# Gates of a conditioned decoder trunk spread by DMA instead of by matmul

## The edit

Each gate is turned by one transpose of `gate_col` into 16 rows of 128, copied by ScalarE, stored to DRAM as one row of 2048, and loaded from there into `gate` on all partitions by a broadcasting DMA; both DMAs are issued by SyncE between the loads of the weight stream, at tile 33 and at the MLP's tile 23. `c` is loaded as two rows on one partition and spread by four matmuls, with the Silu applied on the way out of PSUM, instead of by a broadcasting DMA. The halves of `gate` (slots 9 and 10) join the ring of the pieces after the first 64 until tile 31. Eight pieces are summed in the second norm of layer 0 instead of in the attention. Tile 12 of the stream is loaded after sum 60.

```diff
 UNSPLIT = half_of(T_Q0[0])
-RAW_AFTER = {1: 6, 2: 8, 3: 14}
+RAW_AFTER = {1: 6, 2: 8, 3: 14, 12: 60}
 HALVES = half_of(TILES)
...
-SPREAD_AT = (30, 31, 33, 34) + tuple(T_MLP + 12 + 4 * i for i in range(4))
+GATE_AT = (33, T_MLP + 23)
...
      (27, MID, "cmp scores 0"), (29, MID, "cmp scores 1")]
-    + [(SPREAD_AT[n], MID, f"gate {n}") for n in range(8)])
+    + [(GATE_AT[n], MID, f"gate {n}") for n in range(2)])
 A_USE = ordered(
...
 ATT_SPLIT = [t for t in range(10, T_MLP) if t not in DIRECT]
-ROOM = ({10: 3, 11: 3, 12: 3, 15: 5, 17: 4, 19: 5, 21: 2, 23: 1, 24: 2, 25: 3, 26: 2, 27: 1, 28: 2, 29: 3, 30: 3,
-         31: 4, 33: 4, 34: 4, 35: 2, 36: 3, 38: 3, 39: 4, 40: 2, 41: 3, 42: 2, 43: 3, 44: 2}
-        | {t: 3 for t in range(45, T_MLP)},
+ROOM = ({10: 3, 11: 2, 12: 4, 15: 5, 17: 4, 19: 5, 21: 2, 23: 1, 24: 2, 25: 3, 26: 2, 27: 1, 28: 2, 29: 3, 30: 3,
+         31: 4, 33: 3, 34: 3, 35: 2, 36: 2, 38: 2, 39: 3, 40: 1, 41: 2, 42: 1, 43: 3, 44: 2}
+        | {t: 3 for t in range(45, T_MLP - 1)} | {t: 2 for t in range(T_MLP, T_MLP + 4)},
         {10: 1, 11: 1, 12: 3, 15: 3, 17: 3, 19: 3, 21: 1, 23: 1, 24: 2, 25: 2, 26: 1, 27: 2, 28: 3, 29: 3, 30: 3})
...
 ADA_SUMS = ada_schedule()
-RING, X_RING, LATE_RING = (0, 1, 2), (0, 1, 2, 11, 12, 13, 14), (3, 4, 5, 7, 0, 1, 2, 6, 8)
-X_FROM, X_TO, LATE_FROM = 12, 33, 45
+RING, LATE_RING = (0, 1, 2), (3, 4, 5, 7, 0, 1, 2, 6, 8)
+FIRST_RING = (0, 1, 2, 9, 10)
+X_RING = FIRST_RING + (11, 12, 13, 14)
+X_FROM, X_TO, LATE_FROM = 12, 31, 45
-    if layer == 0 and X_FROM <= t <= X_TO:
-        return X_RING
+    if layer == 0 and t <= X_TO:
+        return FIRST_RING if t < X_FROM else X_RING
     return LATE_RING if layer == 0 and t >= LATE_FROM else RING
...
         cond_ready = count("cond_ready")
+        c_landed, ones_ready, c_spread = count("c_landed"), count("ones_ready"), count("c_spread")
         ada_summed = count("ada_summed")
-        scale_ready, diag_ready = count("scale_ready"), count("diag_ready")
+        scale_ready = count("scale_ready")
+        gate_stored, gate_landed = count("gate_stored"), count("gate_landed")
         blocks_ready = count("blocks_ready", 2)
...
-        def gate_turn(layer, n):
...
-            return GATE_GROUPS.index((layer, (G1, G2)[n // 4], n % 4 * 4, 4))
+        gate_part = (bufb[0:KT, 0, 0:P], pooledT[0:KT, 0, 0:P])
...
+        def gate_last(layer, n):
...
+            return max(q for q, h in enumerate(ADA) if (h.layer, h.vec) == (layer, (G1, G2)[n]))
...
+            def spread_gate(layer, n):
+                i = 2 * layer + n
+                sp.wait_ge(bank_m.free.sem, layer * len(M_USE) + M_USE[f"gate {n}"] + 2)
+                sp.dma_start(gate_row[i].rearrange("(f c) -> f c", f=KT), gate_part[n]).then_inc(gate_stored.sem, 16)
+                if i == 0:
+                    sp.wait_ge(ada_summed.sem, X_LAST + 1)
+                else:
...
+                    sp.wait_ge(x_updated.sem, x_updated.start + x_updated.per_layer * layer + (16 if n else 0))
+                sp.wait_ge(gate_stored.sem, 16 * (i + 1))
+                sp.dma_start(gate[:], gate_row[i:i + 1].partition_broadcast(P)).then_inc(gate_landed.sem, 16)
...
             for n in range(4):
...
                         load(layer * TILES + d + 4)
+                    if t in GATE_AT:
+                        spread_gate(layer, GATE_AT.index(t))
             rows = out.rearrange("(q p) d -> p q d", p=P)
...
             here = Place()
-            for q in range(FIRST_HALVES, FIRST_HALVES + ADA_RING):
+            for q in range(FIRST_HALVES, FIRST_HALVES + len(FIRST_RING)):
                 load_ada(q)
...
-            def spread(t):
...
-                if t not in SPREAD_AT:
+            def gate_turn(t):
...
+                if t not in GATE_AT:
                     return
-                n = SPREAD_AT.index(t)
-                pe.wait_ge(diag_ready.sem, gate_turn(here.layer, n) + 1)
+                n = GATE_AT.index(t)
+                pe.wait_ge(ada_summed.sem, gate_last(here.layer, n) + 1)
                 pe.wait_ge(bank_m.free.sem, bank_m.free.at(here, M_USE[f"gate {n}"]))
-                pe.matmul(bank_m.tile[:], ones, gate[:, n % 4 * 512:(n % 4 + 1) * 512], start=True, stop=True)\
-                    .then_inc(bank_m.full.sem, 1)
+                pe.transpose(bank_m.tile[0:KT, 0:P], gate_col[:], ident).then_inc(bank_m.full.sem, 1)
...
                         pooled(i)
-                spread(t)
+                gate_turn(t)
...
                         turn(k)
-                    spread(t0 + here.value(m, 0, PART_TILES))
+                    gate_turn(t0 + here.value(m, 0, PART_TILES))
...
                 pe.sem_inc(raw_free[s].sem, T_Q0[0] // 4)
+            pe.wait_ge(ones_ready.sem, 1)
+            pe.wait_ge(c_landed.sem, 32)
+            for i in range(4):
+                pe.matmul(ps[i][:], pooledT[0:1, 0, 0:P], (bufa, bufb)[i // 2][0:1, i % 2, :], start=True, stop=True)\
+                    .then_inc(c_spread.sem, 1)
             pe.wait_ge(first_landed.sem, 16)
+            pe.wait_ge(cond_ready.sem, 4)
...
-            def spread(t):
...
-                if t not in SPREAD_AT:
+            def take_gate(t):
...
+                if t not in GATE_AT:
                     return
-                n = SPREAD_AT.index(t)
-                act.wait_ge(bank_m.full.sem, bank_m.full.at(here, M_USE[f"gate {n}"] + 1))
-                act.activation(gate[:, n % 4 * 512:(n % 4 + 1) * 512], bank_m.tile[:], ACT.Copy)\
-                    .then_inc(bank_m.free.sem, 1)
+                n = GATE_AT.index(t)
+                act.wait_ge(gate_stored.sem, 16 * (2 * here.layer + n))
+                take(bank_m, M_USE[f"gate {n}"], gate_part[n], bank_m.tile[0:KT, 0:P])
...
                              bank_s.tile[:])
-                spread(t)
+                take_gate(t)
                 if t in (46, 48, 50):
...
                         rows(k)
-                    spread(t0 + here.value(m, 0, PART_TILES))
+                    take_gate(t0 + here.value(m, 0, PART_TILES))
                 if last:
...
-            act.dma_start(cond[:], c_row.partition_broadcast(P)).then_inc(cond_ready.sem, 16)
-            act.wait_ge(cond_ready.sem, 16)
-            act.activation(cond[:], cond[:], ACT.Silu).then_inc(cond_ready.sem, 1)
+            for i, part in enumerate((bufa, bufb)):
+                act.dma_start(part[0:1].rearrange("p a b -> p (a b)"), c_row[:, i * ADA_K:(i + 1) * ADA_K])\
+                    .then_inc(c_landed.sem, 16)
+            for i in range(4):
+                act.wait_ge(c_spread.sem, i + 1)
+                act.activation(cond[:, i * 512:(i + 1) * 512], ps[i][:], ACT.Silu).then_inc(cond_ready.sem, 1)
             for layer in range(DEPTH):
...
                     if vec in (G1, G2):
+                        n_gate = 2 * layer + (vec == G2)
+                        if n_gate and f == 0 and a == 1:
+                            before = divmod(n_gate - 1, 2)
...
+                            dve.wait_ge(bank_m.full.sem, before[0] * len(M_USE) + M_USE[f"gate {before[1]}"] + 1)
                         whole = gate_col[:, f:f + 1]
...
                             .then_inc(scale_ready.sem, 1)
-                    elif vec in (G1, G2):
...
-                        dve.wait_ge(ada_summed.sem, q + 1)
-                        dve.tensor_tensor(gate[:, first * P:(f + 1) * P].rearrange("p (f c) -> p f c", f=4),
-                                          ident.unsqueeze(1).to_broadcast([P, 4, P]),
-                                          gate_col[:, first:f + 1].unsqueeze(2).to_broadcast([P, 4, P]), ALU.mult)\
-                            .then_inc(diag_ready.sem, 1)
...
-            def spread_landed(n):
...
-                dve.wait_ge(bank_m.free.sem, bank_m.free.at(here, M_USE[f"gate {n}"] + 1))
...
                         split_lo(t0 + t, 1)
+                    if which == 2 and j < 7:
+                        ada_sums(ADA_SUMS.get((here.layer, t0 + j), ()))
...
-                if m in range(4) or m in range(8, 12):
-                    spread_landed(m if m < 4 else m - 4)
+                if m in (0, 8):
+                    dve.wait_ge(gate_landed.sem, 16 * (2 * here.layer + (m == 8) + 1))
                 for tok in range(TOKS):
...
-            dve.wait_ge(cond_ready.sem, 17)
+            dve.memset(pooledT[0:1, 0, 0:P], 1.0).then_inc(ones_ready.sem, 1)
+            dve.wait_ge(cond_ready.sem, 4)
             dve.wait_ge(nv_landed.sem, 16)
```

More of the change, by code:

```diff
@@ L314, in __init__, with build @@
         self.tile, self.full, self.free = tile, full, free
-def build(nc, x_in, x_turned, stream, w_ada, vec, vec_all, c_row, const, out):
+def build(nc, x_in, x_turned, stream, w_ada, vec, vec_all, c_row, const, gate_row, out):
     ctx = ExitStack()
@@ L1883 @@
     out = nc.dram_tensor("out", (T, D), F32, kind="ExternalOutput").ap()
-    build(nc, *args, out)
+    gate_row = nc.dram_tensor("gate_row", (2 * DEPTH, D), F32, kind="Internal").ap()
```

(1 more changed line is left out.)

## The computation

```python
cond = jax.nn.silu(c)                                   # (1, 2048)
for l in range(2):
    mod = (cond @ w_ada[l] + b_ada[l])[:, None, :]      # w_ada[l]: 2048 x 12288
    sh1, sc1, g1, sh2, sc2, g2 = jnp.split(mod, 6, axis=-1)
    h = rmsnorm(x, norm_g[l, 0]) * (1.0 + sc1) + sh1
    proj = h @ w_in[l]
    ...                                                 # pooling mixer and sparse attention
    x = x + g1 * (jnp.concatenate([a_out, o_out], axis=-1) @ w_out[l])
    h2 = rmsnorm(x, norm_g[l, 1]) * (1.0 + sc2) + sh2
    gate, up = jnp.split(h2 @ w_gate_up[l], 2, axis=-1)
    x = x + g2 * ((jax.nn.silu(gate) * up) @ w_down[l])
```

## Baseline

| | |
|---|---|
| time, median of 3 runs | 2291.4 us (2290.54 to 2291.45) |
| the profiled execution: its time | 2289.93 us |
| its span | 2288.1 us |
| TensorE matmul busy | 2179.5 us (95%) |
| VectorE busy | 1598.6 us (70%) |
| ScalarE busy | 996.5 us (44%) |
| mean granted TensorE clock | 0.977 |

### One profiled run, no edit

One profiled execution on the slowest core, in us unless ns is written; L12 is line 12 of the kernel. 1 busy time (PEld: TensorE's weight loads), 2 busy tenths in 40 slices (PEclk: granted clock), 3 DMA queues, 4 the chain that ended last, 5 costly groups with the idle time before them and its releaser, 6 DMA issues.

```text
span 2288.1 us, 26029 instructions
## 1 busy us (share of the span) xinstructions
PE 2179.5 (95%) x9724; PEld 1749.2 (76%) x9724; DVE 1598.6 (70%) x2313; ACT 996.5 (44%) x1480; POOL 204.1 (9%) x390
## 2 busy tenths in 40 slices
PE   5898998699999999999989999989999999999999
PEld 2367776588888888888868877868788888888887
DVE  6878878869667787788784785565875546545555
ACT  2134543454444434434445446556443444444343
POOL 3211112101001111111100110000100000000000
PEclk9899999899999999999999999999999999999999
DMA  9989678769768888898854775345965555555554
GB/s 391 412 341 361 244 294 308 306 227 368 250 245 317 311 322 314 314 326 311 324 202 169 278 275 200 140 155 186 352 258 188 189 196 185 192 193 185 200 186 147
DMA packets 110651, 592.79 MB, mean 259 GB/s; under 512 B 12480, under 2 KB 13120, under 8 KB 63936
## 3 DMA queue, kind: packets, MB, share of 16 engines
q1 hardware_dynamic: 54512, 386.56, 46.4%
q0 software_dynamic: 55584, 203.45, 23.5%
q10 hardware_dynamic: 432, 1.13, 0.1%
HBM read 588.98 MB, written 2.10 MB: 258 GB/s over the span
## 4 chain that ended last, share of the span: by engine, by line
PE 78%; DMA 8%; DVE 8%; issue 3%; ACT 2%; SPq 0%; POOL 0%; DVEq 0%; ACTq 0%; POOLq 0%
PE ps L550 24%; PE ps L555 24%; PE ps L554 24%; DMA ada<-w_ada 3%; DMA raw<-stream 2%; DVE w_lo L1346 2%; DVE ada L1371 2%; DMA val<-w_ada 1%; ACT w_hi L995 1%; DMA kT<-w_ada 1%; PE ps L890 1%; PE ps L755 1%; PE ps L787 1%; PE ps L577 1%; PE ps L841 1%
## 5 line engine op out<-in xcount | busy, mean ns | idle before, releaser
L1346 DVE TENSOR_TENSOR w_lo<-raw,w_hi 128x1024 fp32r<-128x1024 f32 x680 | 818.5, 1223 | 386.4 <-ACT w_hi L995 386.0
L995 ACT ACTIVATE w_hi<-raw 128x1024 fp32r<-128x1024 f32 x680 | 709.3, 1057 | 701.1 <-PE ps L555 615.4
L550 PE MATMUL ps<-w_hi,h_hi 128*128 128x512 f32 x1824 | 732.7, 402 | 5.5 <-DVE w_lo L1346 5.5
L555 PE MATMUL ps<-w_hi,h_lo 128*128 128x512 f32 x1824 | 715.4, 392 | 0.0
L554 PE MATMUL ps<-w_lo,h_hi 128*128 128x512 f32 x1824 | 714.9, 392 | 0.0
L550 PEld LDWEIGHTS ps<-w_hi,h_hi 128*128 128x128 f32 x1824 | 345.6, 189 | 84.5 <-issue 11.3
L554 PEld LDWEIGHTS ps<-w_lo,h_hi 128*128 128x128 f32 x1824 | 345.4, 189 | 75.1 <-issue 5.5
L555 PEld LDWEIGHTS ps<-w_hi,h_lo 128*128 128x128 f32 x1824 | 345.0, 189 | 73.2
L550 PE MATMUL ps<-w_hi,a_hi 128*128 128x512 f32 x896 | 358.6, 400 | 7.3 <-ACT w_hi L995 5.1
L555 PE MATMUL ps<-w_hi,a_lo 128*128 128x512 f32 x896 | 350.3, 391 | 0.0
L554 PE MATMUL ps<-w_lo,a_hi 128*128 128x512 f32 x896 | 350.0, 391 | 0.0
(11 more groups left out here) (188 smaller groups left out, 1395.6 us busy)
## 6 DMA issues: line engine op xcount, KB each, us to landing
raw<-stream SPq DMA_DIRECT2D x360, 1024.0 KB, 4.9
ada<-w_ada POOLq DMA_DIRECT2D x196, 512.0 KB, 6.2
qT<-w_ada POOLq DMA_DIRECT2D x52, 512.0 KB, 6.8
kT<-w_ada POOLq DMA_DIRECT2D x26, 512.0 KB, 7.5
uc<-w_ada POOLq DMA_DIRECT2D x26, 512.0 KB, 7.4
val<-w_ada POOLq DMA_DIRECT2D x25, 512.0 KB, 6.2
pT<-w_ada POOLq DMA_DIRECT2D x25, 512.0 KB, 6.2
x_sb<-w_ada POOLq DMA_DIRECT2D x24, 512.0 KB, 9.0
```

Source lines behind the costliest of these rows:

```text
L550: mm = pe.matmul(bank[:], xh, whi[s][:, k, :], start=begin, stop=False)
L555: mm = pe.matmul(bank[:], xl, whi[s][:, k, :], start=False, stop=end)
L995: act.activation(whi[h % 4][:].rearrange("p k c -> p (k c)"), raw[t % 4][:, a * 1024:(a + 1) * 1024], ACT.Copy).then_inc(hi_ready.sem, 1)
L1346: dve.tensor_tensor(wlo[h % 4][:].rearrange("p k c -> p (k c)"), raw[t % 4][:, a * 1024:(a + 1) * 1024], whi[h % 4][:].rearrange("p k c -> ...
```

## A guess before measuring

TensorE, busy 95% of the span, was taken as the bound; MLP gates -6.9, attention gates -5, transposes +0.5, start -4.5, second norm +2, sums -4 gave about -18 us, so 2273 us, range 2263 to 2284.

## Timing with the edit

Run time went down by 1.3%.

| | before | after |
|---|---|---|
| time, median of 4 runs | 2290.97 us (2287.43 to 2291.45) | 2261.41 us (2256.28 to 2262.27) |
| the profiled execution: its span | 2288.1 us | 2260.3 us |
| TensorE matmul busy | 2179.5 us (95%) | 2170.5 us (96%) |

The kernel became 29.6 us faster: ratio 0.9866, 95% interval 0.9851 to 0.9882. The prediction was 2273 us with a range from 2263 us, so the gain was 12 us larger than forecast and lies outside the range.

A forecast was written before the change was run, and what follows sets the result against it.

The forecast's parts named there:

- the move of eight sums: Layer 0's attention: VectorE's queue loses 9.6 us of sums, which should shorten TensorE's idle time by about 4 us.
- the second norm: Layer 0: two sums of 1.2 us stand ahead of the low half TensorE needs; about 2 us lost once.
- the gates: MLP and attention: 16 spreading matmuls removed, 13.8 us; 6.9 us gained in the MLP, about 5 us in the attention.
- the start: First loads and conditioning: c's broadcast and tile 12 no longer ahead of what TensorE waits for; together 4 to 5 us gained.
- The four transposes: Replacing the gates' spreading matmuls on TensorE, they give back about 0.5 us of the gain.
- the broadcast of c: Start: 1 MB ahead of the constants, 2.6 us at the first slice's 391 GB/s; its four matmuls fall into TensorE's wait.
- the held back tile: Start: tile 12, another MB, held back while TensorE waits for the conditioning, 26.6 us in four waits.
- The other side: Weight-load queue: gate store, wait and broadcast delay each next tile some 6 us, costing 24 us, 2297 us; slower 0.03.

## Looking back

### Why the gain was larger than predicted

**The main cause** of the measured 29.6 us is the move of eight sums of the conditioning out of layer 0's attention. Moved alone, in the kernel before, it made the kernel 17.1 us faster (2274.74 us against 2291.84 us); put back alone, in the changed kernel, it took 12 us of the gain away (17.6 us left). The prediction had it as a gain of 4 us in the attention against a loss of 2 us in the second norm, 2 us net. That is the term that failed. The direction held. Of the other terms the gates gave less than said (7.9 us alone, for 11.4 us) and the start somewhat more than 4 to 5 us; these two misses have opposite signs and partly cancel.

**What was wrong in that term.** I priced the eight sums as VectorE's time, 9.6 us, and let less than half of it reach TensorE. Each sum also sets off the load of a later piece, 0.5 MB. These loads move beside tile 41 of the weight stream, which is loaded on demand because the pooling holds its buffer. From its issue until ScalarE could start on it 10.0 to 12.3 us passed in the four traces that have all eight sums and their loads in the attention, and 7.0 to 8.7 us in the six others, among them one with all eight sums but their loads cut to an eighth. The probabilities that TensorE needs come behind it, and TensorE stalled 5.1 to 5.6 us in the former and 0.3 to 2.0 us in the latter (5.1 us before, 2.0 us after).

Two more things play a part in the attention. In the kernel before, VectorE waited 6.0 us and 4.9 us for a fourth piece in one tile's period, just ahead of the maxima for these probabilities; the changed kernel has no such wait. It is not needed for the loss, though: with all eight sums back and at most three per tile there was none either, and the stage from the first transposes of probabilities to the second norm still took 222.5 us, against 209.4 us. And VectorE's time does count: with the same sums and their eight loads cut to an eighth, the stage took 215.1 us. Of the 13.1 us between 222.5 us and 209.4 us, 3.0 us were lost at and right behind an earlier stall, the first of the attention, at tile 36, which ended before the first added sum started and varies by 2.2 us between traces of the same code; 4.6 us went with the loads and 5.4 us stayed with VectorE's time. This split comes from one trace each, and the timed runs are too scattered to confirm it.

The Trainium skill, page "DMA: Bandwidth & Descriptors", section "Queues, rings and completion order", says that each DMA engine goes round robin between the queues that have work. That fits what is seen here: with the eight sums back, at most three per tile, tile 41's load was issued at 330.07 us and a piece's on another queue at 333.51 us; the tile was there at 342.4 us and the piece at 342.8 us. What is wanted at once was not served ahead of the rest.

**The step from idle time to clock was left out.** Behind the stall of 5.1 us TensorE's granted clock was 0.50 for 5.8 us, at 1.2 GHz, and the work to the next transposes took 10.56 us; behind the stall of 2.0 us it was 1.00 and took 7.68 us. So 2.9 us of the gain came from the clock that the shorter stall left at full speed. It is no rule by length: behind the changed kernel's first stall, 3.1 us, the clock was 0.82 over 9.6 us. The page of before showed a mean clock of 0.93 in that stretch, beside its 11.1 us of idle time, and I only counted the idle time.

**The gates.** I said that 16 matmuls at 0.86 us make 13.8 us, of which 6.9 us count in full in the MLP and 5 us in the attention, less 0.5 us for the transposes: 11.4 us. Alone in the kernel before, the gates by DMA gave 7.9 us. The price of one matmul was right. What failed is the share in layer 0's attention, which was nil: TensorE ran 4.2 us ahead and then waited 8.3 us instead of 4.6 us, for transfers that came hardly earlier (VectorE got its fourth piece at 305.98 us instead of 306.03 us). Once the sums had been moved the gates gave 2.4 us there (209.4 us against 211.8 us), about as much as the first stall varies. In layer 0's MLP they gave 3.1 us of the 3.4 us counted, in layer 1's attention 4.4 us, more than counted, and in layer 1's MLP nothing (7.5 us ahead at its start, 6.8 us at its end), where TensorE waited 4.7 us once for VectorE; layer 1's shares carry the doubt said below. The four transposes cost 0.1 us each.

**The start.** 4 to 5 us were predicted for the broadcast of c and the held back tile together; the trace is 6.7 us ahead at the first transposes of probabilities. With the broadcast of c put back alone, the first product came 2.5 us later, as 1 MB at the first slice's rate says. The lag was 4.6 us at the first landmark behind the first stage and 2.6 us at the second norm, and the kernel kept 23.4 us of its gain instead of 29.6 us, with overlapping intervals. So the megabyte gave 2.5 to 5 us in the trace, about what was predicted for both together. What the held back tile did was not tried alone, but the traces leave nothing for it: with c broadcast again and the tile held back that landmark came at 199.39 us, and in the kernel before with only the sums moved, where the tile is not held back, at 199.55 us.

**The second norm.** A stall of about 2 us was predicted. The low half did come two sums later, at 433.89 us, but TensorE was still busy with its first half tile and waited 0.28 us; the lead fell by 0.6 us. I had the order right and the start of TensorE's first half tile right, but not its pace: its twelve products started over 3.7 us (430.25 to 433.97 us), the first of them 0.43 us apart, where 0.23 us apart would have made 2.5 us, and that hid most of the two sums.

**The other side**, that the gate's store and broadcast hold back the weight stream in its queue, did not come about. In layer 0 the queue stood from 276.05 us, the store's issue, to 284.22 us, the broadcast's, but the next two tiles of the stream were issued at 285.06 us, 7.1 us after the transposes at tile 34 (277.96 us); before, they came 8.0 us after these (287.75 and 295.70 us). What the broadcast does add is 1 MB beside the load of tile 36, the tile of the first stall. With the sums moved and the gates still by matmul that stall was 2.0 us, with both changed 3.1 us, a difference smaller than that between traces of the same code; it was not tried by itself.

**The ring.** The two more buffers brought nothing: without them the kernel was as fast, 30.7 us ahead of before.

**Not settled.** The load of x, 2 MB, was issued 5 us ahead of tile 36 in the kernel before and 15 us ahead of it in the changed kernel, whose ring of idle buffers ends two tiles earlier. It may be a part of the first stall; no run moved it alone. Layer 1 differs by up to 5 us between traces with the same code there, and I have no cause for it; the totals of single experiments carry that much doubt.

### What to carry to other kernels

Background work that is spread over a critical stage has two prices, its engine's time and its transfers; ask for each period which load is made on demand there, and keep the other traffic away from it. Where TensorE stalls for a transfer, removing TensorE's own work in front of the stall can buy nothing until the stall is gone (here 4.2 us won and lost again), and shortening a stall can pay twice, by the wait and by the clock behind it (3.0 us and 2.9 us here). Before a difference between two traces is put down to an edit, look whether it lies behind the first instruction that the edit changed: 3.0 us of a loss of 13.1 us did not.

### What the runs showed that was not expected

- The sums moved alone and the gates alone gave 17.1 us and 7.9 us; the gates gave 0 us in layer 0's attention without the move, and 2.4 us there with it.
- The store of a gate, 8 KB, let the queue go on only 8.2 us after its issue in layer 0 (276.05 to 284.22 us) and 7.4 us in the MLP (565.61 to 572.98 us), while pieces and tiles were moving. Both times the tile of the weight stream issued 0.4 us ahead of it in the same queue was still in flight, and in all eight traces with the store its four landings came 0.1 to 0.4 us after that tile's:

```profile
276.05 0.37 SPq L463 DMA_DIRECT2D gate_row<-bufb  x1
284.22 0.34 SPq L470 DMA_DIRECT2D gate<-gate_row  x1
285.06 0.81 SPq L458 DMA_DIRECT2D raw<-stream  x2
```

- Two executions whose code is the same in layer 1 differ there by up to 5 us: the run with the eight sums back was 12.9 us behind the changed kernel at the end of layer 0 and 7.8 us behind at the last transposes, and the one with two sums back went from 2.9 us to 8.2 us behind.
